# Other positions of projection and output pieces in the interleaved plan of a hybrid decoder trunk

**Trace summary.** One profiled execution on the slowest core, in us unless ns is written; L12 is line 12 of the kernel. 1 busy time (PEld: TensorE's weight loads), 2 busy tenths in 40 slices (PEclk: granted clock), 3 DMA queues, 4 the chain that ended last, 5 costly groups with the idle time before them and its releaser, 6 DMA issues.

```text
span 1544.5 us, 31690 instructions
## 1 busy us (share of the span) xinstructions
PE 1376.2 (89%) x12391; PEld 1205.4 (78%) x12391; DVE 889.5 (58%) x2670; ACT 549.8 (36%) x1197; POOL 445.5 (29%) x628
## 2 busy tenths in 40 slices
PE   2868899989898999998999899998999999889896
PEld 2757789778786889876787789987878898779665
DVE  4986746463697535555746543656456444644537
ACT  4435443324333533322452334332642533421011
POOL 4341533522002351432310154352200433331001
PEclk9988999989898999998999999997999999999889
DMA  6322123422233423342322333342313415354501
GB/s 176 96 82 71 55 85 110 130 73 87 59 101 120 130 70 108 102 106 70 113 67 86 113 102 112 109 144 59 114 59 118 111 58 125 137 112 95 148 10 59
DMA packets 167563, 149.84 MB, mean 97 GB/s; under 512 B 63440, under 2 KB 155352, under 8 KB 165752
## 3 DMA queue, kind: packets, MB, share of 16 engines
q1 hardware_dynamic: 96696, 76.38, 17.7%
q10 hardware_dynamic: 70720, 71.44, 15.2%
HBM read 124.42 MB, written 23.37 MB: 96 GB/s over the span
## 4 chain that ended last, share of the span: by engine, by line
PE 64%; DVE 19%; ACT 6%; issue 5%; POOL 3%; DMA 1%; SPq 1%; DVEq 0%; ACTq 0%; POOLq 0%
PE psum L2389 17%; PE psum L2384 16%; PE psum L2718 6%; DVE r L1723 4%; PE psum L2696 3%; PE psum L2637 3%; DVE r L2097 3%; PE psum L2548 2%; PE psum L2636 2%; PE psum L2456 2%; POOL rs L1214 1%; ACT r L1504 1%; POOL wlo L1189 1%; PE psum L2634 1%; DVE QE L2118 1%
## 5 line engine op out<-in xcount | busy, mean ns | idle before, releaser
L1189 POOL TENSOR_TENSOR wlo<-wraw,whi 128x256 fp32r<-128x256 f32 (+1 forms) x448 | 345.9, 807 | 425.9 <-ACT whi L1233 425.9
L2389 PE MATMUL psum<-whi,hhi 128*128 128x256 f32 (+1 forms) x896 | 267.7, 299 | 4.3 <-ACT th L1320 2.0
L2389 PE MATMUL psum<-whi,hlo 128*128 128x256 f32 (+1 forms) x896 | 259.0, 289 | 0.0
L2389 PE MATMUL psum<-wlo,hhi 128*128 128x256 f32 (+1 forms) x896 | 258.6, 289 | 0.0
L2384 PE MATMUL psum<-hhi,whi 128*128 128x288 f32 (+2 forms) x672 | 231.7, 345 | 7.8 <-ACT r L1354 5.6
L2384 PE MATMUL psum<-hhi,wlo 128*128 128x288 f32 (+2 forms) x672 | 220.3, 328 | 0.0
L2384 PE MATMUL psum<-hlo,whi 128*128 128x288 f32 (+2 forms) x672 | 220.3, 328 | 0.0
L2718 PE MATMUL psum<-wraw,mixT 128*128 128x256 f32 x768 | 179.8, 395 | 6.8 <-DVE xo L2314 6.8
L2389 PEld LDWEIGHTS psum<-whi,hhi 128*128 128x128 f32 x896 | 176.9, 197 | 11.1 <-issue 7.0
L2389 PEld LDWEIGHTS psum<-wlo,hhi 128*128 128x128 f32 x896 | 177.0, 198 | 0.7 <-issue 0.5
L1211 POOL TENSOR_SCALAR rs<-mv 128x4 f32<-128x4 f32 (+1 forms) x54 | 10.4, 192 | 575.1 <-DVE mv L2280 574.3
(11 more groups left out here) (355 smaller groups left out, 2298.6 us busy)
## 6 DMA issues: line engine op xcount, KB each, us to landing
wraw<-in_w_in ACTq DMA_DIRECT2D x50, 1024.0 KB, 5.4
wraw<-in_w_out ACTq DMA_DIRECT2D x14, 1024.0 KB, 5.5
x<-xo SPq DMA_DIRECT2D x48, 128.0 KB, 2.3
r<-x SPq DMA_DIRECT2D x10, 512.0 KB, 5.4
r<-in_c_rot SPq DMA_DIRECT2D x4, 1088.0 KB, 7.2
wraw<-in_w_in ACTq DMA_DIRECT2D x4, 1056.0 KB, 5.9
r<-WTm SPq DMA_DIRECT2D x4, 1024.0 KB, 11.9
r<-VTm SPq DMA_DIRECT2D x4, 1024.0 KB, 5.9
```

The lines of the kernel that those rows point to most:

```text
L1189: nc.gpsimd.tensor_tensor(wlo[:, hslot[b], ks, 0:width], wraw[:, wslot[b], ks, 0:width], whi[:, hslot[b], ks, 0:width].bitcast(F32), ALU.s ...
L2389: mm = nc.tensor.matmul(bank.t[:, 0:width], x[:, kt, c], w[:, sl, kt, 0:width], start=first, stop=last)
```

**Timings so far.**

- time, median of 3 (lowest to highest): 1546.32 us (1545.02 to 1550.65)
- the profiled execution: time, span: 1546.32 us, 1544.5 us
- granted TensorE clock, mean: 0.934 of full speed
- TensorE matmuls: 1376.2 us, 89% of the span
- TensorE weight loads (beside the matmuls): 1205.4 us, 78%
- VectorE: 889.5 us, 58%
- ScalarE: 549.8 us, 36%
- GpSimd: 445.5 us, 29%

**Computes.**

```python
for l in range(DEPTH):                       # DEPTH = 2, D_MODEL = 1024
    h = rmsnorm(x, norm_w[l])
    proj = jnp.einsum('bld,de->ble', h, w_in[l]).astype(f32)      # 3592 columns
    ...
    s5_out, s5_hre, s5_him = s5_mixer(s5_x, ...)
    ho, hg_new = chunked_gated_recurrence(hq, hk, to_heads(hg_i, HGRN_HEADS), log_f, hg_s[l].astype(f32))
    hg_out = from_heads(head_norm(ho))
    mh, mc_new, mn_new, mm_new = mlstm_chunked(mq, mk, mv, log_ig, log_fg, ...)
    ml_out = from_heads(head_norm(jax.nn.sigmoid(to_heads(ml_o, MLSTM_HEADS)) * mh))
    ro, rt_new = chunked_gated_recurrence(rq, rk, rv, log_g, rt_s[l].astype(f32))
    rt_out = from_heads(head_norm(ro))
    mixed = jnp.concatenate([s5_out * jax.nn.silu(s5_g), hg_out * jax.nn.silu(hg_g),
                             ml_out * jax.nn.silu(ml_g), rt_out * jax.nn.silu(rt_g)], axis=-1)
    x = x + jnp.einsum('ble,ed->bld', mixed.astype(x.dtype), w_out[l])
y = rmsnorm(x, final_norm_w)
```

**Patch.** The lists of positions in PLACES get other values and keep their lengths. The number of pieces of each stage, their order, and every instruction's shape and operands stay; other is only between which steps of the mixer a piece stands, on all engines at once.

```diff
--- before.py
+++ after.py
@@ -315,22 +315,22 @@
 
 
 PLACES = {
-    ("hg", 0): (5, 5, 5, 8, 8, 11, 11, 13, 13, 14, 14, 14, 17, 17, 17, 22, 23, 23, 23, 25, 25, 26, 26, 29, 29, 30, 30, 30, 30, 33, 33, 33, 33, 34, 34, 35),
-    ("ml", 0): (1, 3, 4, 4, 6, 8, 8, 8, 8, 8, 8, 10, 10, 12, 12, 13, 13, 15, 15, 16, 16, 16),
-    ("rt", 0): (1, 1, 1, 1, 1, 4, 4, 4, 5, 5, 5, 7, 8, 8, 8, 8, 8, 10, 11, 12, 13, 15, 16),
-    ("s5", 0): (0, 12, 12, 12, 19, 23, 28),
-    ("hg", 1): (3, 3, 3, 3, 6, 6, 8, 8, 8, 11, 11, 11, 17, 17, 17, 17, 17, 17, 17, 17, 17, 20, 20, 23, 23, 23, 23, 23, 26, 26, 26, 31, 31, 32, 32, 32, 33, 33, 33, 35, 38, 38, 38, 38, 40, 40, 40, 41, 41, 41, 41, 41, 42, 42, 42, 44, 44, 44, 44, 44, 44, 44, 44, 45, 45, 45, 45, 46, 46, 46, 46, 46, 46, 47, 47, 47, 47, 47),
-    ("ml", 1): (1, 3, 3, 4, 4, 5, 5, 7, 7, 9, 9, 11, 11, 13, 13, 14, 14, 15, 15, 16, 16, 16, 16, 18, 18, 19, 21, 21),
-    ("rt", 1): (1, 3, 3, 3, 4, 4, 4, 7, 7, 7, 9, 9, 10, 11, 11, 11, 11, 12, 12, 12, 12, 15, 17, 20, 21),
-    ("s5", 1): (0, 10, 12, 13, 14, 15, 20),
-    ("hg", 2): (3, 3, 3, 3, 8, 8, 8, 10, 10, 10, 16, 16, 16, 17, 17, 17, 20, 20, 20, 25, 25, 27, 27, 28, 29, 29, 29, 30, 30, 30, 30, 30, 30, 32, 34, 34, 34, 34, 35, 35, 35, 35, 35, 36, 36, 36, 36, 36, 36, 36, 36, 36, 38, 38, 38, 38),
-    ("ml", 2): (1, 3, 4, 4, 5, 7, 7, 8, 8, 8, 8, 10, 10, 12, 12, 13, 13, 14, 14, 15, 16, 17),
-    ("rt", 2): (1, 1, 1, 2, 4, 4, 4, 4, 6, 6, 6, 8, 8, 8, 10, 11, 11, 11, 11, 11, 11, 15, 16),
-    ("s5", 2): (0, 13, 16, 16, 18, 22, 28),
-    ("hg", 3): (3, 3, 3, 8, 8, 11, 11, 16, 16, 16, 16, 19, 20, 25, 25, 26, 27, 29, 29, 29, 29, 29, 29, 34, 34, 34, 34, 34, 35, 35, 35, 35, 38, 38, 38, 38, 40, 40, 40, 41, 42, 42, 43, 43, 43, 43, 43, 43, 43, 43, 45, 45, 45, 45, 45, 45, 46, 46, 47, 47, 48, 49, 49),
-    ("ml", 3): (1, 2, 2, 2, 5, 5, 5, 6, 6, 8, 8, 9, 11, 11, 11, 12, 12, 12, 13, 13, 13, 15, 15, 17, 17, 17, 19, 19, 20, 20, 21, 21),
-    ("rt", 3): (1, 1, 2, 3, 3, 4, 4, 8, 8, 8, 11, 13, 13, 13, 13, 13, 13, 13, 13, 13, 15, 16, 17),
-    ("s5", 3): (1, 4, 7, 9, 11, 11, 11, 11, 11, 11, 11, 12, 15, 19, 21),
+    ("hg", 0): (5, 5, 5, 7, 7, 7, 7, 13, 13, 14, 14, 14, 17, 17, 17, 22, 23, 23, 23, 26, 26, 26, 26, 29, 29, 30, 30, 30, 30, 33, 33, 33, 33, 34, 34, 34),
+    ("ml", 0): (1, 3, 4, 4, 6, 8, 8, 9, 9, 10, 10, 11, 11, 12, 12, 13, 13, 15, 15, 16, 16, 16),
+    ("rt", 0): (1, 1, 1, 1, 1, 1, 4, 4, 5, 5, 5, 7, 8, 8, 8, 9, 9, 11, 11, 12, 13, 15, 16),
+    ("s5", 0): (0, 12, 12, 12, 18, 22, 28),
+    ("hg", 1): (3, 3, 3, 3, 8, 8, 8, 8, 8, 11, 11, 11, 16, 16, 16, 16, 16, 17, 17, 17, 17, 20, 20, 25, 25, 25, 26, 26, 29, 29, 29, 34, 34, 34, 34, 34, 35, 35, 35, 35, 38, 38, 38, 38, 38, 38, 38, 41, 41, 41, 41, 42, 42, 42, 42, 42, 42, 43, 43, 43, 43, 43, 43, 45, 45, 45, 45, 46, 46, 46, 46, 46, 46, 47, 47, 47, 47, 47),
+    ("ml", 1): (1, 3, 3, 4, 4, 5, 5, 7, 7, 9, 9, 11, 11, 12, 12, 13, 13, 15, 15, 17, 17, 18, 18, 20, 20, 21, 21, 21),
+    ("rt", 1): (1, 3, 3, 3, 4, 4, 4, 7, 7, 7, 8, 8, 8, 11, 11, 12, 12, 12, 13, 13, 13, 16, 17, 20, 21),
+    ("s5", 1): (0, 12, 12, 12, 14, 16, 22),
+    ("hg", 2): (3, 3, 3, 3, 8, 8, 8, 11, 11, 11, 16, 16, 16, 17, 17, 17, 20, 20, 20, 25, 25, 25, 25, 26, 26, 26, 26, 26, 26, 29, 29, 29, 29, 32, 32, 32, 32, 32, 33, 33, 33, 33, 33, 36, 36, 36, 36, 36, 36, 37, 37, 37, 37, 37, 37, 37),
+    ("ml", 2): (1, 3, 4, 4, 5, 7, 7, 8, 8, 9, 9, 11, 11, 12, 12, 13, 13, 15, 15, 16, 16, 16),
+    ("rt", 2): (1, 1, 1, 3, 4, 4, 4, 4, 5, 5, 5, 7, 8, 8, 8, 9, 9, 10, 10, 10, 11, 15, 16),
+    ("s5", 2): (0, 13, 13, 13, 19, 22, 28),
+    ("hg", 3): (3, 3, 3, 8, 8, 11, 11, 16, 16, 17, 17, 20, 20, 25, 25, 25, 26, 27, 27, 29, 29, 29, 29, 34, 34, 34, 34, 34, 35, 35, 35, 35, 38, 38, 38, 38, 41, 41, 41, 41, 41, 41, 42, 42, 42, 42, 43, 43, 43, 43, 45, 45, 45, 45, 46, 46, 46, 46, 47, 47, 47, 47, 47),
+    ("ml", 3): (1, 3, 3, 4, 4, 5, 5, 7, 7, 9, 9, 9, 11, 11, 11, 12, 12, 12, 13, 13, 13, 15, 15, 17, 17, 17, 17, 20, 20, 20, 21, 21),
+    ("rt", 3): (1, 1, 1, 3, 3, 4, 4, 8, 8, 8, 12, 12, 13, 13, 13, 13, 13, 13, 13, 13, 15, 16, 17),
+    ("s5", 3): (1, 4, 6, 8, 10, 10, 10, 10, 10, 11, 11, 12, 15, 19, 21),
 }
 SET_PIECES = ("t0", "t1", "t2", "t3", "k0", "k1")
 LAST_ORDER = [(b, t) for b in (0, 1) for t in range(3)] + [(b, t) for b in (0, 1) for t in (3, 4)] + [(b, t) for b in (2, 3) for t in range(NCH + 1)]
```

**Estimate beforehand.** The prediction took TensorE's order to bound the kernel, with only its waits of about 168 us movable. From 1546.3 us it took off 16 us recovered and added 7 us given back: 1537 us, between 1522 and 1553 us.

**Effect.** Change in run time: +1.2%.

The kernel after takes 1562.5 us (median of 7 runs, 1555.74 to 1570.64) against 1545.3 us (1541.28 to 1550.65) in the same runs of the kernel before: 1.0118 times as long, 95% interval 1.0091 to 1.0146. By this ratio that is 18.2 us slower; the forecast was 1537 us. Here and in the experiments a difference in us is the ratio's, times the median of the kernel before in the same runs, and can differ from the difference of two medians by 1 to 2 us. The profiled execution of the kernel after is a long one of its runs (span 1568.8 us), so its trace is used to find a cause and the runs to give its size.

What follows compares the result with a forecast made beforehand.

Steps and rivals of the forecast that it cites:

- TensorE's order bounds the kernel: Where the change acts, TensorE is busy 89% of the span; 1376.2 us of matmuls stay, only about 168 us of waits move.
- A third of 47.3 us of waits is recovered: Pieces newly put ahead of moved steps, argued from the hg stage of pass 1, were to recover 16 us of waits.
- The three waits: TensorE waits: mixer steps for VectorE's normalised output 18.7 us, HGRN2 score steps for its products 17.0, output steps for ScalarE's score copy 11.6.
- For fillers missing elsewhere 7 us are given back: Fewer pieces before the sample chunk's last state update (45), and in ("hg", 2) fewer behind the output step: 7 us lost.
- The strongest way to the other side: Six pieces in a row meet decay-chain pieces on VectorE and ScalarE; TensorE stops for PSUM banks: 16 us unrecovered, 8 added, 1554 us.
- all ways to a slower kernel: Slower outcome given chance 0.22, against 0.50 for faster and 0.28 for within half a per cent.
- the stretch that the forecast wanted to fill: From 400 to 500 us, holding stage ("hg", 1), where TensorE was idle 14.4 us.

**Why the prediction was wrong.**

The forecast was a gain of 9 us, 1537 us with a range from 1522 to 1553 us. The kernel took 1562.5 us, 18 us more than before (ratio 1.0118, interval 1.0091 to 1.0146).

**The main cause.** In pass 1 the new positions make TensorE wait in two places where it didn't before: in the hg stage for PSUM banks that ScalarE empties late, and at the end of the ml stage for mixer steps that have no piece ahead of them. Four fifths of the loss is made in that pass: with only pass 1's four lists new the kernel was 14.5 us slower than the kernel before (1560.0 us); with all lists new but these, 3.9 us (1547.9 us). The 14.5 us are two halves.

- The hg list of pass 1 costs 7.4 us by itself (1551.3 us). Some copies of finished pieces out of PSUM, which ScalarE does, now stand behind its steps AX and Q of HGRN2's decay chain. ScalarE takes its steps in the order of the plan. In the trace of the kernel after it waits 5.27 us in AX for VectorE while a full PSUM bank stands behind that step, and TensorE, whose pieces share three banks in turn, waits 7.15 us for it. With the same order on TensorE and VectorE, and only ScalarE's copies put ahead of AX and Q, the kernel took 1544.9 us, 1.2 us over the kernel before and not to be told from it: some 6 of the 7.4 us are back.
- The last nine entries of the ml list of pass 1 cost 7.1 us (1550.5 us with the new ml and rt lists of that pass, 1542.2 us with the nine put back; the rt list alone gave 1544.2 us, level with before). Too few pieces are left for two steps beside the short sample chunk, and TensorE stops 2.69 us at one of them. With two pieces moved back to that step it stopped 2.72 us at the other, and the time stayed (1549.9 us).

The two halves leave nothing for the s5 list of pass 1, which was not run alone.

Step by step:

- *TensorE's order bounds the kernel, no instruction is added, so its 1376.2 us of matmuls stay and only idle time can move.* The first part is borne out: it carries 64% of the chain in both kernels, with 12391 matmuls each. The second is wrong. TensorE was busy 1385.4 us after the change, 9.2 us more, at a lower granted clock (0.926 over the span against 0.934). An idle stretch can be paid for twice: in the trace with the ml and rt lists new TensorE was busy 1.03 us of 3.70 us, and the next 3.8 us had a granted clock of 0.61, partly at 1.2 and partly at 2.4 GHz.
- *A third of 47.3 us of waits is recovered, 16 us, because the new lists put pieces ahead of the transpose of chunk 0's output and of chunk 3's scores in the hg stage of pass 1.* This is the step that failed. The three waits came to 44.7 us, 2.6 us less, and the third was assumed. The 47.3 us are those of the whole kernel. In the stage that the argument is about they were 9.8 us, of which the wait ahead of the transposes, where five entries were to help, was 0.8 us; after the change they were 10.0 us. The step also left out what a position does to the engines that empty the banks. Between two steps of TensorE the position makes no difference to TensorE (23 and 25 are the same to it) and all the difference to ScalarE. Pieces like those that were to fill the waits now waited themselves: 18.3 us in all for ScalarE's copies, where they had waited 2.0.
- *For fillers missing elsewhere 7 us are given back.* Mis-sized and in the wrong place. It named the hg stages of passes 1 and 2; what measured 7.1 us is the end of the ml list of pass 1, which the prediction did not look at. The s5, rt and ml lists were taken as neutral without a row for any of them. For pass 2 the lists were also misread: at index 32 the old one has one entry and not none, and with the six at 30 it has seven ahead of the same transpose, where the new one has five. In the trace of the kernel after the hg stage of pass 2 is 2.5 us shorter over the same number of matmuls.
- *The strongest way to the other side: pieces meet the decay chain on the engines that empty their banks, 1554 us.* The mechanism is the one of the hg half. It was given less weight than it had: all ways to a slower kernel had a chance of 0.22, and its own 1554 us lay outside the stated range. The trace of before already held a sign of it: TensorE stopped there 3.5 us for a bank that VectorE was to empty, in the stretch that the forecast wanted to fill.

On half clock the Trainium skill, page "TensorE: Matmul & The Clock Gate", section "HAM oscillation — how this bites in real kernels", takes half of the throttled time as the price. By that rule an estimate from the mean clocks is 2 x 0.066 x 1544.5 = 204 us at half clock before and 2 x 0.074 x 1568.8 = 232 us after, so 28 us more at a price of 14 us; the traces show 9.2 us more busy time. That part of the half clock falls on idle time would explain the difference, but it is not shown.

**What stays open.** The 3.9 us of the other passes: in that kernel's trace 8.7 us are gained up to the s5 stage of pass 2 and 9.5 given back up to that of pass 3. The entries that do it were not tried. How much of the 7 us of the ml half is the wait and how much the clock behind it was not separated by a run: in the trace the stage has 3.7 us more idle and 3.0 us more busy time, but over the whole execution TensorE was no busier than before (1375.6 against 1376.2 us). In the hg half the wait of TensorE for ScalarE's copies late in the stage was 6.1 us with the new list and still 4.5 us with the copies put early, and how much of the gain comes from it was not separated. One stall of 5.14 us inside a piece of the rt stage stands in the trace of the full change, is 1.85 us with only pass 1's lists new, and is missing with the ml and rt lists alone; its cause isn't shown.

**What to carry to other kernels.**

When every engine walks one plan, the place of a piece is a place on each engine: ask of every moved piece not only which step of TensorE it stands ahead of, but which waiting step of the engine that empties its bank it now stands behind. With three banks in turn, the fourth piece finds the first one's bank still full if its copy stands behind such a step (7.15 us here), and the cure is an earlier copy, not another matmul. Read waits in the stage that a change is argued for, and not in the sum over the kernel: 9.8 us stood there of the 47.3. A piece that fills one wait is missing from the next: moving two of them only moved the 2.7 us, so fillers are to be counted over the whole stage, above all at its end, before a gain is written down.

**What the runs showed of the hardware that was not expected.**

A short wait of TensorE can cost more than its length. After a stretch with 0.99 us busy of 3.50 in the kernel after, the granted clock was 0.50, 1.2 GHz (busy time of TensorE first, granted clock third from the end):

```profile
647.50:651.00 3.50, 0.99 (x16) 0.86 (x15) 3.10 (x17) 1.40 (x9) 2.20 (x4) 0.91 0.91 279
651.00:654.50 3.50, 3.38 (x16) 3.38 (x17) 0.77 (x5) 2.83 (x13) 3.50 (x6) 0.50 0.17 37
```

The kernel before has a wait of 3.33 us at 617 us, and from 619.8 to 626.6 us its granted clock is 0.50 as well. The same 64 matmuls of the sample chunk (L2646) took 3.85 us in the kernel before and 6.57 us in the run with two pieces put back into the ml list, where they follow the 2.72 us wait. In the two profiled executions with the hg list of pass 1 new, busy and idle time of TensorE fell together when ScalarE's copies were put early: from 1378.1 to 1371.7 us busy and from 177.0 to 171.5 us idle, for the same matmuls in the same order. These are single executions, and the time at half clock is not set by one wait: with the ml and rt lists of pass 1 new the busy time of the whole execution stayed at 1375.6 us.
